# Conditioning rows of an adaLN encoder on VectorE alone, in 512-column chunks, with the first shift and scale taken by feature halves

## The diff under test

All conditioning chunks are now formed on VectorE, in chunks of 512 columns that are loaded as two halves of the contraction (1 MB each, four steps of `ada` for each half); `ada_whole` and GpSimd's spread copies of `c` are gone. The first shift and scale are treated apart: for each half of the features (512 of shift and 512 of scale) eight loads of 512 KB, one for each row block, are accumulated by VectorE in eight steps of 1024 columns (`pre`); the sums, the normalisation, the transposes and the high and low parts are then done for that half of the features. The loads of the second half alternate with the projection's first units. Those units are reordered: units 0, 1, 2 are the first halves of the contraction of chunks 0, 1, 2, units 3, 4, 5 their second halves (`in_unit`), and TensorE does the second half's sums and transposes between units 2 and 3. The constants are loaded in two parts, the tables behind the first units. In attention one 512-column chunk is formed between the first q/k/v units and another at heads 5 and 6.

```diff
-AC = 256
-ARING = 2
-V_PRE = 8
...
+AC = 512
+AK = KT // 2
+A_IN = 8
...
+        def in_unit(u):
+            return (u % 3, u // 3) if u < 6 else (u // 2, u % 2)
...
+            def load_pre(half, k):
+                src = rows(l0_ada_w)[:, k, 0:2 * D].rearrange("p (s n) -> p s n", s=2)
+                sp.dma_start(pre_w[half][:, k], src[:, :, half * HALF:(half + 1) * HALF]).then_inc(pre_load[half * KT + k], 16)
...
-            for v in range(V_OWN):
-                sp.dma_start(pre_w[:, v], rows(l0_ada_w)[:, :, v * AC:(v + 1) * AC]).then_inc(pre_load[v], 16)
...
+            for k in range(KT):
+                load_pre(0, k)
+            sp.dma_start(xs[:, :, :], xv).then_inc(x_in, 16)
+            load_in(0)
+            for u, ks in ((1, range(0, 4)), (2, range(4, 6)), (3, range(6, 8))):
+                for k in ks:
+                    load_pre(1, k)
+                load_in(u)
+            sp.dma_start(cst[:, C_TRI:C_N], consts[:, C_TRI:C_N]).then_inc(table_in, 16)
+            sp.wait_ge(b_zero, 1)
+            for u in range(4, 2 * N_IN):
+                load_in(u)
+                if 6 <= u < 6 + 2 * A_IN:
+                    a = u - 6
+                    load_ada(a // 2, a % 2, l0_ada_w, l0_ada_b, 2 * D + (a // 2) * AC)
...
 @block.vector
+            def ada(c, half, more=0):
+                dve.wait_ge(a_load[half], (32, 16)[half] * (c + 1) + more * (32, 16)[half])
+                if half == 0:
+                    dve.wait_ge(a_sum, c + 1 + more)
+                acc = ada_acc[:, c % 2, :]
+                for j in range(AK):
+                    k = AK * half + j
+                    ins = nc.vector.scalar_tensor_tensor(out=acc, in0=ada_w[:, half, j, :], scalar=cact[:, k:k + 1],
+                                                         in1=acc if k else ada_b[:, :], op0=ALU.mult, op1=ALU.add)
...
+            def pre(half, ks):
+                dve.wait_ge(pre_bias, 16)
+                acc = pre_sum(half)
+                for k in ks:
+                    dve.wait_ge(pre_load[half * KT + k], 16)
+                    bias = mods[:, 1, 0:2, half * HALF:(half + 1) * HALF]
+                    ins = nc.vector.scalar_tensor_tensor(out=acc, in0=pre_w[half][:, k], scalar=cact[:, k:k + 1],
+                                                         in1=acc if k else bias, op0=ALU.mult, op1=ALU.add)
...
-            for v in range(0, V_PRE, 2):
-                ada(v, v // 2)
+            pre(0, range(KT))
             dve.wait_ge(x_in, 16)
+            norm_pre(0)
+            low_pre(0)
             low(U_RET)
-            scale(0, V_PRE)
-            norm(0)
-            low_T(0)
...
+            pre(1, range(0, 4))
+            low(U_RET + 1)
+            pre(1, range(4, 6))
+            low(U_RET + 2)
+            pre(1, range(6, 8))
+            low(U_RET + 3)
+            norm_pre(1)
+            low_pre(1)
+            low(U_RET + 4)
+            low(U_RET + 5)
+            dve.wait_ge(table_in, 16)
+            for u in range(6, 2 * N_IN):
+                low(U_RET + u)
+                if u < 6 + 2 * A_IN:
+                    ada((u - 6) // 2, u % 2)
...
             low(U_QKV + 1)
+            ada(A_AT, 0)
             low(U_QKV + 2)
+            ada(A_AT, 1)
             low(U_QKV + 3)
...
+                if h in (5, 6):
+                    ada(A_AT + 1, h - 5)
...
 @block.tensor
+            def sum_pre(half):
+                pe.wait_ge(p_acc, half + 1)
+                mm(bank[:, 7, :], ones, pre_sum(half)[:, 1, :], start=True, stop=True).then_inc(p_sum, 1)
+                mm(bank[:, 3, :], ones, pre_sum(half)[:, 0, :], start=True, stop=True).then_inc(p_sum, 1)
...
+            keep_busy(36, 0)
+            sum_pre(0)
+            turn_pre(0)
+            pe.wait_ge(hT_done, 2)
+            for u in range(2 * N_IN):
+                cc, kg = in_unit(u)
+                if u == 3:
+                    sum_pre(1)
+                    turn_pre(1)
+                    pe.wait_ge(hT_done, 4)
+                if kg == 0 and u >= 6:
+                    pe.wait_ge(proj_out, cc + 1)
+                product(U_RET + u, 0, 4, 4 * kg, hT_hi, hT_lo, [bank[:, PAIRS[cc % 3][t], :] for t in range(TT)],
+                        kg == 0, kg == 1)
+                if u >= 8 and u % 2 == 0:
+                    ada_sum((u - 8) // 2)
...
-            pe.wait_ge(cb_done, 2)
-            ada_whole(V1, cb1)
-            ada_whole(V1 + 1, cb1)
             pe.wait_ge(arope, 3)
...
-                if h in (1, 3):
-                    ada_whole(V1 + 2 + h // 2, cb1)
```

More of the change, by code:

```diff
@@ L55 @@
 N_TAB = 16
-AC = 256
-ARING = 2
-V_PRE = 8
[L61 to L65, removed]
+AC = 512
+AK = KT // 2
+A_IN = 8
+A_FIN = A_IN
+A_L1 = A_FIN + 4
+A_FF = A_L1
+A_AT = A_FF + N_FF - 1
+A_END = A_AT + 2
+HALF = D // 2
 C_ID = 0
 C_ONE = C_ID + P
-C_TRI = C_ONE + P
+C_EPS = C_ONE + P
+C_TRI = C_EPS + 8
 C_IOTA = C_TRI + P
@@ L132, in encoder @@
         hi = sb("hi", [HRING, UW], F32R)
-        ada_w = sb("ada_w", [ARING, KT, AC])
-        ada_b = sb("ada_b", [ARING, AC])
-        ada_acc = sb("ada_acc", [ARING, AC])
+        ada_w = sb("ada_w", [2, AK, AC])
+        ada_b = sb("ada_b", [AC])
+        ada_acc = sb("ada_acc", [2, AC])
         mods = sb("mods", [2, 3, D])
@@ L169, in encoder @@
         squares = at("squares", [TT, D], R + 28 * KW)
-        pre_w = at("pre_w", [V_OWN, KT, AC], R)
-        pre_b = at("pre_b", [V_OWN, AC], R + 8 * V_OWN * KW)
+        pre_w = [at(f"pre_w{i}", [KT, 2, HALF], R + 32 * i * KW) for i in range(2)]
         proj = at("proj", [N_IN, TT, CB], R + 16 * KW)
@@ L239, in encoder @@
         w_used = sem("w_used")
-        a_load = [sem(f"a_load{i}") for i in range(ARING)]
-        a_free = [sem(f"a_free{i}") for i in range(ARING)]
-        pre_load = [sem(f"pre_load{i}") for i in range(V_OWN)]
+        a_load = [sem(f"a_load{i}") for i in range(2)]
+        a_free = [sem(f"a_free{i}") for i in range(2)]
+        pre_load = [sem(f"pre_load{i}") for i in range(2 * KT)]
+        pre_bias = sem("pre_bias")
+        p_step = sem("p_step")
+        p_acc = sem("p_acc")
+        p_sum = sem("p_sum")
+        p_out = sem("p_out")
+        p_ready = sem("p_ready")
+        p_zero = sem("p_zero")
+        table_in = sem("table_in")
         a_acc = sem("a_acc")
-        cb_done = sem("cb_done")
         a_step = sem("a_step")
@@ L286, in encoder @@
         resid = sem("resid")
-        row_out = [sem(f"row_out{i}") for i in range(ARING)]
+        row_out = sem("row_out")
         row_in = sem("row_in")
@@ L338, in encoder, with in_ends, pre_sum @@
         stored = sem("stored")
+        def in_unit(u):
+            return (u % 3, u // 3) if u < 6 else (u // 2, u % 2)
+        def in_ends(cc):
+            return 3 + cc if cc < 3 else 2 * cc + 1
+        def pre_sum(half):
+            return hs[:, :, half * HALF:(half + 1) * HALF]
         def rows(w):
@@ L358, in _ @@
             sp.sem_inc(w_used, RING)
[L359 to L363, removed]
+            for i in range(2):
+                sp.sem_inc(a_free[i], 1)
+            sp.sem_inc(a_sum, 2)
+            sp.sem_inc(a_out, 1)
             sp.sem_inc(proj_out, 3)
@@ L381, in load_pair, with load_ada @@
                     sp.dma_start(dst_ap[:, :, g, :], wv[:, k0:k0 + 4, cols]).then_inc(w_load[b % RING], 16)
[L383 to L387, removed]
+            def load_ada(c, half, w, bias, col, more=0):
+                sp.wait_ge(a_free[half], c + 1 + more)
+                sp.dma_start(ada_w[:, half], rows(w)[:, AK * half:AK * half + AK, bass.ds(col, AC)]).then_inc(a_load[half], 16)
+                if half == 0:
+                    sp.dma_start(ada_b[0:1, :], bias.unsqueeze(0)[:, bass.ds(col, AC)]).then_inc(a_load[half], 16)
@@ L422, in _ @@
                     load(b + 2, fd_v[:, bass.ds(it * 4 + 2 * q, 2), :], it * 6)
-                    for a in range(2 * q, 2 * q + 2):
-                        load_ada(v + a, l1_ada_w, l1_ada_b, it * (4 * AC) + a * AC, it * 2)
+                    for half in range(2):
+                        load_ada(A_FF + q, half, l1_ada_w, l1_ada_b, it * (2 * AC) + q * AC, it * 2)
             load(U_QKV - 1, fd_v[:, 2 * (N_FF - 1):2 * N_FF, :])
-            v += V_FF
             for k in range(6):
@@ L429, in _ @@
                 load(U_QKV + k, qkv_v[:, 4 * kg:4 * kg + 4, n * CB:(n + 1) * CB])
-            for a in range(2):
-                load_ada(v + a, l1_ada_w, l1_ada_b, (V_FF + a) * AC)
+                if k in (2, 3):
+                    load_ada(A_AT, k - 2, l1_ada_w, l1_ada_b, (A_AT - A_L1) * AC)
             for k in range(4):
@@ L434, in _ @@
                 load(U_AOUT + k, ao_v[:, 4 * kg:4 * kg + 4, n * CB:(n + 1) * CB])
-            for a in range(2, 4):
-                load_ada(v + a, l1_ada_w, l1_ada_b, (V_FF + a) * AC)
+            for half in range(2):
+                load_ada(A_AT + 1, half, l1_ada_w, l1_ada_b, (A_AT + 1 - A_L1) * AC)
             def load_gate_up(e, b, col, more):
@@ L531, in _ @@
```

(195 more changed lines are left out.)

138 lines of the change are left out of this document (40 added, 98 removed).

## The program it belongs to

```python
c_act = jax.nn.silu(c)
for i in range(2):
    mod = c_act @ ada_w + ada_b                    # (1, 6144): six rows of 1024
    sh1, sc1, g1, sh2, sc2, g2 = jnp.split(mod, 6, axis=-1)
    h = rmsnorm(x, n1) * (1 + sc1) + sh1
    m = retention_mixer(h) if i == 0 else gqa_mixer(h)
    x = x + g1 * m
    h = rmsnorm(x, n2) * (1 + sc2) + sh2
    f = swiglu(h) if i == 0 else moe_swiglu(h)
    x = x + g2 * f
fsh, fsc = jnp.split(c_act @ final_ada_w + final_ada_b, 2, axis=-1)
out = rmsnorm(x, final_norm_g) * (1 + fsc) + fsh
```

## Where the time went without the edit

| | |
|---|---|
| time, median of 3 | 1686.3 us (1685.72 to 1687.44) |
| the profiled execution | 1687.12 us, span 1685.3 us |
| TensorE (PE) busy | 1589.8 us, 94% |
| VectorE (DVE) busy | 1385.7 us, 82% |
| ScalarE (ACT) busy | 982.5 us, 58% |
| GpSimd (POOL) busy | 128.8 us, 8% |
| moved by DMA | 498.39 MB, 296 GB/s on average |
| chain that ended last | PE 89%, DVE 6%, ACT 2%, issue 2%, DMA 1% |

### One profiled run, no edit

One profiled execution on the slowest core, in us unless ns is written; L12 is line 12 of the kernel. 1 busy time (PEld: TensorE's weight loads), 2 busy tenths in 40 slices (PEclk: granted clock), 3 DMA queues, 4 the chain that ended last, 5 costly groups with the idle time before them and its releaser, 6 DMA issues.

```text
span 1685.3 us, 22078 instructions
## 1 busy us (share of the span) xinstructions
PE 1589.8 (94%) x7100; PEld 1279.8 (76%) x7100; DVE 1385.7 (82%) x1233; ACT 982.5 (58%) x810; POOL 128.8 (8%) x148
## 2 busy tenths in 40 slices
PE   4899969899997988999999999999999999999995
PEld 3688737688886778888888888888888888888884
DVE  3899578888887657888888888888888888888887
ACT  2444532433434545776776776776776776776774
POOL 1198030000004000000000000000000000000000
PEclk9799988999999999999999999999999999999998
DMA  9788607778885414998998999998998999999992
GB/s 317 274 304 307 211 13 265 255 270 287 293 312 183 161 57 181 353 369 325 352 368 325 352 368 326 349 370 326 350 370 326 348 367 330 349 367 330 348 367 107
DMA packets 264960, 498.39 MB, mean 296 GB/s; under 512 B 15472, under 2 KB 95408, under 8 KB 264800
## 3 DMA queue, kind: packets, MB, share of 16 engines
q1 hardware_dynamic: 263168, 491.51, 82.0%
q0 software_dynamic: 1456, 5.42, 1.0%
q10 hardware_dynamic: 304, 1.06, 0.2%
HBM read 496.87 MB, written 1.06 MB: 295 GB/s over the span
## 4 chain that ended last, share of the span: by engine, by line
PE 89%; DVE 6%; ACT 2%; issue 2%; DMA 1%; SPq 0%; DVEq 0%; ACTq 0%
PE bank L1551 26%; PE bank L1553 26%; PE bank L1552 26%; PE bank L1521 2%; PE bank L1847 2%; PE bank L1860 2%; DVE lo L968 1%; PE bank L1626 1%; PE bank L1531 1%; PE bank L1546 1%; DVE hs L1013 1%; ACT hi L567 1%; DMA pre_b<-in_l_ada_b 1%; DVE ada_acc L985 0%; DMA stage<-in_l_ret_w_out 0%
## 5 line engine op out<-in xcount | busy, mean ns | idle before, releaser
L968 DVE TENSOR_TENSOR lo<-stage,hi 128x2048 fp32r<-128x2048 f32 x411 | 942.6, 2296 | 160.2 <-ACT hi L567 154.6
L567 ACT CAST hi<-stage 128x2048 fp32r<-128x2048 f32 x411 | 785.6, 1913 | 401.7 <-PE bank L1553 369.1
L1551 PE MATMUL bank<-hi,hg_hi 128*128 128x512 f32 x896 | 358.0, 400 | 2.4 <-DVE lo L968 2.2
L1553 PE MATMUL bank<-hi,hg_lo 128*128 128x512 f32 x896 | 353.8, 395 | 0.0
L1552 PE MATMUL bank<-lo,hg_hi 128*128 128x512 f32 x896 | 353.6, 395 | 0.0
L1551 PEld LDWEIGHTS bank<-hi,hg_hi 128*128 128x128 f32 x896 | 168.0, 188 | 41.8 <-DVE lo L968 2.6
L1553 PEld LDWEIGHTS bank<-hi,hg_lo 128*128 128x128 f32 x896 | 168.0, 187 | 40.9
L1552 PEld LDWEIGHTS bank<-lo,hg_hi 128*128 128x128 f32 x896 | 168.2, 188 | 38.5
L1551 PE MATMUL bank<-hi,eaT_hi 128*128 128x512 f32 x448 | 177.4, 396 | 1.8 <-DVE eaT_lo L1382 1.8
L1552 PE MATMUL bank<-lo,eaT_hi 128*128 128x512 f32 x448 | 176.9, 395 | 0.0
L1553 PE MATMUL bank<-hi,eaT_lo 128*128 128x512 f32 x448 | 176.7, 394 | 0.0
(11 more groups left out here) (246 smaller groups left out, 1426.8 us busy)
## 6 DMA issues: line engine op xcount, KB each, us to landing
stage<-in_l_moe_w_gate SPq DMA_DIRECT2D x224, 512.0 KB, 4.5
stage<-in_l_moe_w_up SPq DMA_DIRECT2D x224, 512.0 KB, 4.8
stage<-in_l_moe_w_down SPq DMA_DIRECT2D x224, 512.0 KB, 4.4
ada_w<-in_l_ada_w SPq DMA_DIRECT2D x42, 1024.0 KB
stage<-in_l_ret_w_in SPq DMA_DIRECT2D x48, 512.0 KB, 7.1
stage<-in_l_ffn_w_gate SPq DMA_DIRECT2D x22, 512.0 KB, 7.8
stage<-in_l_ffn_w_up SPq DMA_DIRECT2D x22, 512.0 KB, 8.5
stage<-in_l_ffn_w_down SPq DMA_DIRECT2D x22, 512.0 KB, 8.6
```

The costliest lines, as they stand in the source:

```text
L567: nc.scalar.copy(hi[:, b % HRING, :], stage[:, b % RING, :]).then_inc(hi_done, 1)
L968: nc.vector.tensor_tensor(lo[:, b % RING, :], stage[:, b % RING, :], hi[:, b % HRING, :].bitcast(F32), ALU.subtract).then_inc(lo_done, 1)
L1551: mm(dst_ap, a_hi, w_hi, start=first, stop=False)
L1553: return mm(dst_ap, a_lo, w_hi, start=False, stop=last)
```

## On the chip

About level: a run takes 0.48% less time than it did.

The changed kernel takes 1678.9 us (median of 6, 1675.3 to 1681.44) against 1686.55 us for the kernel before in the same comparison: a ratio of 0.9952, 95% interval 0.9940 to 0.9965. It is 7.6 us faster, where 21 were forecast, and lies just above the forecast range. The profiled execution is the fastest of the six, 1675.3 us with a span of 1673.3 us, so its stages add up to 12.0 us less than the profile before and not to 7.6.

The account below looks back on a forecast made before the run. TensorE, busy throughout the projection from 59.09 us, was taken as the bound, so an earlier start moves later stages forward. Net 15 us there plus 6 in attention: 21 off 1686.3, giving 1665 us, between 1653 and 1678.

Parts of the forecast that it names:

- The start: Up to and into the input projection: first matmul near 30 us, three units done by about 55 to 57; net gain 15 us.
- low clock and loads: In the input projection: about 5 us lost to a second low-clock spell and loads needing about 340 GB/s instead of 295.
- Attention: Whole-row and bias products leave TensorE's chain, partly covering softmax waits; 6 of 12 us counted as gain.
- The heads: Attention heads: three whole-row products of 3.5 us leave TensorE, VectorE gets 3 us pieces at heads 5 and 6.
- A later stage that loses no time would simply move forward: From the projection's first matmul on, TensorE is nearly always busy, so later stages shift with the earlier start.
- The feed-forward stage: The feed-forward stage should stay as it is, with no gain or loss.
- The strongest way to the other side: Projection's loads and VectorE fall behind TensorE by 1.3 us in 16 units, attention pieces gain nothing: about 1692 us.

## Afterwards

### Why the prediction was wrong

The forecast was 1665 us, 21 us off; measured were 1678.9, 7.6 us off. The main cause: the start of the kernel gave what was forecast, and two costs of the change that the forecast did not contain took most of it back. One is the order of ScalarE's work in the q/k/v stage, 6.4 us in the trace; the other is the place of TensorE's stationary operands in SBUF, 5.7 us by the median. With both repaired, and VectorE's pieces moved out of two attention heads, the changed kernel took 1665.95 us. That this is the forecast time does not bear out the forecast's terms: in that trace attention, from the last activation transposed in the feed-forward stage to the first residual, took 108.7 us against 112.0 before, 3.3 us less and not 6, while the projection ended 18.1 us earlier and not 15. As an estimate from the traces and, for the pace, the medians: 16.5 us gained at the start (forecast 15), about 2 in the output projection (forecast nothing), 6.3 lost in attention (forecast 6 gained) and about 5.7 by the pace (forecast nothing) leave some 6.5 us, close to the 7.6 measured.

- **The start, forecast to gain 15 us net: right in sum and in its order, with two sizes off that offset each other.** The first projection matmul was forecast near 30 us and stood at 32.1 (before 59.1); three half contractions until 48 to 50, and it was 51.3; a gap until 55 to 57, and it was 58.3. So, with the 17 us of work of three units already done, the projection starts again 0.8 us ahead of 59.1 and not some 3; but the forecast took off about 5 us for low clock and loads, of which about 1.3 came (17 and 0.8, less the 16.5 measured), with the loads at 304 GB/s where 340 were thought necessary and TensorE busy for 127.92 of 128.20 us. The projection ended 16.5 us earlier. That the two misses cancelled is luck.
- **Attention, forecast to gain 6 us: the step that failed; it lost 6.3.** The forecast priced what left TensorE's chain and what VectorE got, but not where the change put ScalarE's copy of the conditioning columns (in a part of the diff that is not shown above): in ScalarE's queue ahead of the casts of the last two q/k/v units. The copy waits for a sum that TensorE does only after the fourth unit; the casts wait behind the copy; TensorE waits for the casts. The part from the end of the fourth unit to the squares of the last took 20.9 us instead of 13.6. With that copy moved behind the two casts and nothing else changed, it took 14.5, and the kernel 1673.51 us.
- **The heads, within that 6 us: mis-sized.** Four whole-row products, some 16 us of TensorE's time, left the heads, and the stretch from the squares of the last q/k/v unit to the first residual was 1.9 us shorter (55.8 instead of 57.7). TensorE waited for VectorE's normalisation of heads for 10.1 us in all (before 4.3) and once for the rotated queries for 6.1, where two of the products used to stand; and the matmuls that stayed were busy for 39.6 us instead of about 34, at a granted clock of 0.88 where it had been 1.00. With VectorE's two pieces moved behind the heads the stretch was 2.6 us shorter in the trace (2.3 us by the medians, less than the intervals can tell).
- **"A later stage that loses no time would simply move forward": wrong by the pace of every 512-column matmul.** The change moves a 128-byte tile elsewhere (in a part of the diff that is not shown above), so the activation tiles, which are TensorE's stationary operands (what its LDWEIGHTS instructions load), begin 480 bytes past a multiple of 512 instead of 96; the larger accumulator shifts them by 2048 more, which leaves that remainder as it is. 512-column matmuls then start 234.1 to 234.3 ns apart instead of 233.2, and an expert takes 127.03 us instead of 126.46. The kernel before with only that 128-byte tile moved took 1692.23 us against 1685.74; the changed kernel with the activation tiles 384 bytes lower, at 96 again, took 1673.19 against 1678.9 in another comparison (4.9 us less, counted from the kernel before in each). The Trainium skill, "SBUF — State Buffer", section "Operand start alignment", says that an operand must start at a multiple of its element's size, 4 bytes for fp32: both places do, so both are legal, and the measured times are what tells them apart.
- **The feed-forward stage, forecast to stay as it is: right.** From its first gate and up matmul to its last down matmul it took 202.2 us against 202.5.
- **The strongest way to the other side, the projection falling behind its loads or VectorE: did not happen.** TensorE waited 0.3 us in the 128 us behind the restart.

What stays open: which places other than 96 and 480 are fast or slow, whether the period is 512 bytes or 256, and by what mechanism the place changes the pace; only two places with either remainder were timed. That the stationary operands matter, and not something else in the region that moved with them, is argued: they are all that these matmuls read there. The output projection's gain of about 2 us was not tested alone.

### What to carry to other kernels

When a change alters the size or order of SBUF allocations, compare the distance between matmuls, or the length of a stage that the change does not touch, before explaining the rest: here 128 bytes cost about 6 us, more than a third of what the change gained at the start. When work moves between engines, follow each new wait through the in-order queue that it enters: a copy that is cheap (0.59 us) held back two casts that TensorE needed. Work that fills an engine's waits is worth less when removed than its own duration: some 16 us of products gone from TensorE shortened the heads by 1.9 us, with longer waits and a lower granted clock in their place.

### What the runs showed of the hardware

- The place in SBUF of the region with TensorE's stationary operands changes the pace of 512-column matmuls (on operands rounded to fp32r) by 0.4%: 233.2 ns between starts at 96 bytes past a multiple of 512 (the program of before and that of after), 234.1 to 234.3 ns at 480 (again both programs), at a granted clock of 1.00 in the expert stage. By the medians that is 5.7 us for the program of after and 6.5 for that of before.
- The granted clock was lower in the attention heads of the kernel that leaves TensorE less work there: 0.88 over 55.8 us with 39.63 us busy, 1.00 over 57.7 us with 50.00 us busy.
- A copy of 0.59 us that waits in ScalarE's queue for TensorE held the cast behind it: ScalarE was idle for 9.15 us with the cast's input loaded, and with the order of the two swapped the stretch took 14.5 us instead of 20.9.
